# Closing residual rows of a transformer layer: additions on GpSimd, squares by quarters, a last tile in two halves

### What does this kernel compute?

```python
def _rmsnorm(x, g, eps=RMS_EPS):
    y = x * lax.rsqrt(jnp.mean(x * x, axis=-1, keepdims=True) + eps)
    return y * g

for l in range(DEPTH):                      # DEPTH 1, D_MODEL 2048, SEQ 8192, D_FF 5632
    h = _rmsnorm(x, pre_mix_g[l])
    ...                                     # differential attention and gMLP, output projection: mix
    x = x + _rmsnorm(mix, post_mix_g[l])
    h = _rmsnorm(x, pre_ffn_g[l])
    f = (jax.nn.silu(h @ w_gate[l]) * (h @ w_up[l])) @ w_down[l]
    x = x + _rmsnorm(f, post_ffn_g[l])      # the change is in this line
```

### What was edited?

GpSimd adds the residual for tiles 0 to 6 and for the first 1024 columns of tile 7; VectorE adds the other 1024. A square is taken of each quarter row after its accumulation, and a short reduction adds up the four sums. Tile 7 is scaled in two halves and stored in two.

```diff
     def _(e):                                   # SyncE
-        for t in range(NT - NGU, NT):
+        for t in range(NT - NGU, NT - 1):
             e.wait_ge(y_ready, t + 1)
             e.dma_start(out=out_d[t * 128:(t + 1) * 128, :], in_=acc[t]).then_inc(y_out, 16)
-        e.wait_ge(y_out, 16 * NT)
+        t = NT - 1
+        e.wait_ge(y_ready, NT)
+        e.dma_start(out=out_d[t * 128:(t + 1) * 128, 0:1024], in_=acc[t][:, 0:1024]).then_inc(y_out, 16)
+        e.wait_ge(y_last, 1)
+        e.dma_start(out=out_d[t * 128:(t + 1) * 128, 1024:D], in_=acc[t][:, 1024:D]).then_inc(y_out, 16)
+        e.wait_ge(y_out, 16 * (NT + 1))
...
     def _(e):                                   # GpSimd, after its last load
+        for t in range(NT):
+            n = D if t < NT - 1 else 1024
+            e.wait_ge(y_scaled, t + 1)
+            e.wait_ge(x1_in[t % NGU], 16 * (t // NGU + 1))
+            e.tensor_tensor(acc[t][:, 0:n], acc[t][:, 0:n], x1b[t % NGU][:, 0:n], ALU.add).then_inc(y_ready, 1)
...
         for t in range(NT):                     # ScalarE
-            e.wait_ge(dn_acc, 32 * (NG - 2) + 4 * (t + 1))
-            e.activation(gsq_f, acc[t], AF.Square, accum_out=smc(160 + t)).then_inc(f_ssq, 1)
+            for n in range(4):
+                e.wait_ge(dn_acc, 32 * (NG - 2) + 4 * t + n + 1)
+                e.activation(gsq_f[:, n * 512:(n + 1) * 512], acc[t][:, n * 512:(n + 1) * 512], AF.Square,
+                             accum_out=smc(96 + 4 * t + n)).then_inc(f_ssq, 1)
...
         def final_norm(t):                      # VectorE
             rs = smc(168 + t)
-            e.wait_ge(f_ssq, t + 1)
+            e.wait_ge(f_ssq, 4 * t + 4)
+            chain(e.reduce_sum(smc(160 + t), smc(96 + 4 * t, 4), AX.X))
             e.tensor_scalar(rs, smc(160 + t), 1.0 / D, RMS_EPS, ALU.mult, ALU.add).then_inc(f_var, 1)
             e.wait_ge(f_std, t + 1)
             chain(e.reciprocal(rs, rs))
-            chain(e.scalar_tensor_tensor(acc[t], acc[t], rs, g4b, ALU.mult, ALU.mult))
+            if t < NT - 1:
+                e.scalar_tensor_tensor(acc[t], acc[t], rs, g4b, ALU.mult, ALU.mult).then_inc(y_scaled, 1)
+                return
+            lo, hi = slice(0, 1024), slice(1024, D)
+            e.scalar_tensor_tensor(acc[t][:, lo], acc[t][:, lo], rs, g4b[:, lo], ALU.mult, ALU.mult).then_inc(y_scaled, 1)
+            chain(e.scalar_tensor_tensor(acc[t][:, hi], acc[t][:, hi], rs, g4b[:, hi], ALU.mult, ALU.mult))
             e.wait_ge(x1_in[t % NGU], 16 * (t // NGU + 1))
-            e.tensor_tensor(acc[t], acc[t], x1b[t % NGU], ALU.add).then_inc(y_ready, 1)
+            e.tensor_tensor(acc[t][:, hi], acc[t][:, hi], x1b[t % NGU][:, hi], ALU.add).then_inc(y_last, 1)
```

More of the change, by code:

```diff
@@ L282, in build_nc @@
     x1_in = [sem("x1_in%d" % i) for i in range(NGU)]
+    y_scaled = sem("y_scaled")
     y_ready = sem("y_ready")
+    y_last = sem("y_last")
     y_out = sem("y_out")
```

### Where does the old version spend its time?

How to read it: one execution, slowest core, us unless ns; L and a number is a source line. 1 busy time by engine, 2 the same in 40 slices (tenths; PEclk the granted TensorE clock), 3 DMA queues, 4 the chain that set the end, 5 groups by cost and what they waited for, 6 DMA issues and landing times.

```text
span 3163.1 us, 52431 instructions; the slowest of 8 cores (3143.7 to 3163.1 us)
## 1 busy us (share of the span) xinstructions
PE 2929.9 (93%) x20100; PEld 1469.9 (46%) x20100; DVE 1455.4 (46%) x2234; ACT 1260.5 (40%) x1522; POOL 122.6 (4%) x214
## 2 busy tenths in 40 slices
PE   3366899999999998999999999989999999999996
PEld 1123355555555454555555555544444444444442
DVE  4425256565655548644444444477233333333327
ACT  1145455555655555555555555544100000000002
POOL 0000000000000000000000000030000000000000
PEclk9678899999999999999999999999999999999998
DMA  9662367677757745232323232454754444444425
GB/s 196 133 108 62 92 126 170 121 166 126 175 118 154 110 91 124 52 70 62 72 66 67 67 68 55 86 122 160 135 92 80 80 80 80 78 71 73 72 64 190
DMA packets 85585, 325.33 MB, mean 103 GB/s; under 512 B 24544, under 2 KB 43232, under 8 KB 57568
## 3 DMA queue, kind: packets, MB, share of 16 engines
q0 software_dynamic: 24912, 220.47, 38.0%
q1 hardware_dynamic: 58704, 88.93, 10.2%
q10 hardware_dynamic: 1728, 12.58, 1.2%
HBM read 447.98 MB, written 21.00 MB: 148 GB/s over the span
## 4 chain that ended last, share of the span: by engine, by line
PE 85%; DVE 5%; DMA 4%; issue 2%; ACT 2%; SPq 1%; POOL 0%; another core or an unknown queue 0%; DVEq 0%; ACTq 0%; POOLq 0%
PE ps L696 14%; PE ps L693 14%; PE ps L727 14%; PE ps L804 10%; PE ps L812 10%; PE ps L827 10%; PE ps L712 8%; PE ps L776 3%; PE ps L667 2%; PE ps L654 1%; DMA wq<-w_q 1%; DMA r_scr<-r 1%; DMA xtokb<-x_all 1%; DMA qT<-ksta 1%; DVE oacc L1312 0%
## 5 line engine op out<-in xcount | busy, mean ns | idle before, releaser
L997 ACT ACTIVATE Ea<-ps 128x1024 bf16<-128x1024 f32 x512 | 496.3, 1022 | 370.4 <-PE ps L713 367.8
L997 ACT ACTIVATE Eb<-ps 128x1024 bf16<-128x1024 f32 x512 | 496.2, 1022 | 346.2 <-PE ps L713 346.2
L1283 DVE TENSOR_TENSOR oacc<-ps,oacc 128x774 f32<-128x774 f32 x240 | 230.7, 961 | 139.7 <-PE ps L727 131.8
L696 PE MATMUL ps<-wv,xTb 128*128 128x512 bf16 x1024 | 246.3, 383 | 8.6 <-issue 8.4
L693 PE MATMUL ps<-xTb,wk 128*128 128x512 bf16 x1024 | 246.9, 385 | 5.3 <-DVE rt L1257 3.4
L696 PE MATMUL ps<-wv,xTa 128*128 128x512 bf16 x1024 | 241.9, 380 | 5.9 <-DVE Vpa L1268 4.2
L693 PE MATMUL ps<-xTa,wk 128*128 128x512 bf16 x1024 | 242.0, 380 | 0.0
L1040 ACT ACTIVATE sgta<-ps 128x512 f32<-128x512 f32 x44 | 26.3, 597 | 518.0 <-PE ps L804 517.9
L1445 DVE TENSOR_TENSOR acc<-ps,acc 128x512 f32<-128x512 f32 x288 | 196.8, 690 | 52.2 <-DVE acc L1445 32.1
L827 PE MATMUL ps<-wda,acta 128*128 128x512 bf16 x768 | 173.6, 382 | 0.0
L804 PE MATMUL ps<-h2Ta,gub 128*128 128x512 bf16 x704 | 166.3, 379 | 2.4 <-ACT h2Ta L1033 1.2
(11 more groups left out here) (253 smaller groups left out, 3630.3 us busy)
## 6 DMA issues: line engine op xcount, KB each, us to landing
gub<-w_gate_up POOLq DMA_DIRECT2D x44, 1024.0 KB, 10.7
xTb<-xT POOLq DMA_DIRECT2D x16, 2048.0 KB, 22.4
xTa<-xT POOLq DMA_DIRECT2D x15, 2048.0 KB, 16.4
xtoka<-x_all POOLq DMA_DIRECT2D x26, 1024.0 KB, 7.7
xtokb<-x_all POOLq DMA_DIRECT2D x26, 1024.0 KB, 7.5
wda<-w_down POOLq DMA_DIRECT2D x12, 1024.0 KB, 17.8
wdb<-w_down POOLq DMA_DIRECT2D x10, 1024.0 KB, 18.8
wo<-w_out POOLq DMA_DIRECT2D x4, 2048.0 KB, 17.0
```

The costliest lines, as they stand in the source:

```text
L696: ins = e.matmul(ps[:, bank, :], X[:, k, (u - 4) * 128:(u - 3) * 128], wv[:, k, :], start=k == 0, stop=k == KC - 1)
L997: e.activation(Eb[s // 2 % 2][:, 2 * (s % 2) + i, :], ps[:, 2 * i:2 * i + 2, :].rearrange("p a b -> p (a b)"), AF.Exp, scale=0.125).then_i ...
L1283: e.tensor_tensor(o2, p2, o2, ALU.add)
```

### What were the times without the change?

| | |
|---|---|
| median of 3 runs | 3159.3 us (3158.13 to 3283.12) |
| profiled execution, its own time | 3164.64 us |
| its span (slowest core; cores 3143.7 to 3163.1) | 3163.1 us |
| TensorE / VectorE / ScalarE / GpSimd busy | 2929.9 / 1455.4 / 1260.5 / 122.6 us |
| time that TensorE waited for an accumulation, 3080 to 3164 us | 8.3 us, 6 times |
| last stretch, 3140 to 3149 us: TensorE / VectorE busy | 4.85 / 7.32 us of 9 |

### Faster or slower?

About level: a run takes 0.37% less time than it did.

The kernel with the change took 3148.45 us (median), the kernel before, on the same chip, 3161.86. The ratio is 0.9963, 95% interval 0.9951 to 0.9975: 0.37% faster, 11.7 us of 3159.3, where about 16 had been forecast. The medians are over all executions; the ratio compares only those in which no half of the chip ran at a lower granted clock (up to 3673 us in the change).

What follows compares the result with a forecast made beforehand. VectorE was taken to bound the closing pass, and TensorE after the change. The pass saving of 14.6 us and a tail of about 11 us instead of 12.1 made about 16 us less: 3143 us, range 3137 to 3150.

Steps and rivals of the forecast that it cites:

- VectorE sets the pace of the closing pass, and relieved of 2.29 us a tile it no longer does: Closing pass, from tile 1: moving seven tiles' 2.29 us additions to GpSimd lets TensorE pace, 6.91 us a tile, not 9.03.
- The pass ends 14.6 us sooner: Closing pass: the last two products' accumulations are done at about 3136.4 us instead of 3151.0.
- GpSimd adds a row in 4.2 us and VectorE keeps 6.1 us of work, each less than a tile's 6.91, so TensorE sets the pace: Closing pass, per tile: 4.2 us for 2048 columns on GpSimd; VectorE's accumulation 2.5, scaling 2.35, small steps and waits 1.2.
- If GpSimd's additions stop VectorE altogether, a tile costs 11.2 us and the kernel is slower: Closing pass, strongest way to a slower time: 2.2 us more for each of seven tiles, kernel about 3178 us.
- If the engines hold each other up over SBUF, up to 3 us return: Tail: GpSimd still adds tile 6 when the last tile's scaling begins; mutual hold-up over SBUF costs up to 3 us.
- A tail of about 11 us, against 12.1 before: From the last accumulations to the span's end: about 11 us instead of 12.1.
- The quarter square saves about 1.2 us in the tail, and the reduction gives back 0.25: Tail: squaring a quarter row instead of 1.91 us saves about 1.2 us; joining the quarters costs 0.25.
- The half store saves perhaps 0.5 us: Tail, last store: storing half takes perhaps 0.5 us less.
- The work is shared by halves on two engines, 3.6 us instead of 4.8: Tail, last tile: scaling and adding by halves on two engines takes some 3.6 us instead of 4.8.

### Why was the prediction right in the pass and wrong in the tail?

The change took 11.7 us off the kernel (ratio 0.9963); some 16 us had been forecast. **The main cause is that the residual additions left VectorE, so that TensorE could run through the closing pass:** from the pass's first accumulation to its last it took 56.5 us instead of 71.8. With the additions of seven tiles moved to GpSimd, and nothing else changed, it took 56.2; with the quarter squares and the halved last tile but all additions on VectorE, 67.2. What follows the last accumulation, the tail, took 15.7 us instead of 12.1, and there the forecast failed.

- *VectorE sets the pace of the closing pass, and relieved of 2.29 us a tile it no longer does.* Right. A tile fell from 9.03 to 6.89 us, and TensorE's wait for accumulations (8.3 us) vanished. Its granted clock was 1.00 over the pass (2.4 GHz) where it had been 0.94: before, behind two of its six waits, there were stretches of some 2 us at 0.50, the lower level of 1.2 GHz.
- *The pass ends 14.6 us sooner.* Nearly right, 15.4, but partly by luck, since two errors offset each other: the count began from the pass's second accumulation instead of the first (1.7 us too little gain), and tile 6's scaling, ahead of the last two accumulations, was held for 1.15 us.
- *GpSimd adds a row in 4.2 us and VectorE keeps 6.1 us of work, each less than a tile's 6.91, so TensorE sets the pace.* The outcome was right, with some luck in the reason. The addition took 4.53 us, but because VectorE's scaling stood until it ended, the two times had to be added and not compared one by one: 4.53 us and the 2.36 us until the next addition make 6.89, which fitted by 0.02 us. The Trainium skill (GPSIMD Engine Reference, section 3.1 Elementwise — side-by-side cycle accounting) gives 4497 ns for an addition of this size; the trace agrees (4.50 to 4.53 us).
- *If GpSimd's additions stop VectorE altogether, a tile costs 11.2 us and the kernel is slower.* This did not happen. The accumulations, which read one of their inputs from PSUM, took 2.47 us for four beside a running addition as they did without one (2.48).
- *If the engines hold each other up over SBUF, up to 3 us return.* They do, and this belonged in the sum in full, with no "if". Whenever an operation of VectorE with two SBUF inputs met a running addition of GpSimd, the later one stood until the other ended. In the pass this cost no more than the 1.15 us at tile 6. In the tail VectorE's last addition ended 7.05 us after the scaling began; the free operations (1.27, 1.27, 0.17 and 1.2) make 3.9, so 3.1 us were lost. With the scaling's factor read from PSUM (the gain left out), and thus one SBUF input, the scaling of a row took 2.35 us beside a running addition instead of 3.50, the pass fell from 56.5 to 55.3 us and the tail from 15.7 to 13.6. The Trainium skill (SBUF — State Buffer, section Who interferes with whom) states that a VectorE instruction with two SBUF inputs contends with a GpSimd instruction that reads SBUF, and calls the contention for the ports that they share an exclusive lock. The runs agree (3.50 us against 2.35).
- *A tail of about 11 us, against 12.1 before.* This is the step that failed: 15.7 were measured. Its terms add up to some 9.5 us, and only half of the 3 us for SBUF was put on top. Besides, a whole term was missing: GpSimd's closing DRAIN, which ends only 7.5 us after GpSimd's last addition. Before the change it had ended some 120 us before the program did. The change gave GpSimd the last tile's first half, and so a last addition ending at 3139.2; SyncE was done at 3143.3, and the program ended at 3147.0, some 3.4 us later than the stores needed. That the DRAIN alone does this was shown in the kernel before: a single 0.19 us addition on GpSimd behind everything else lengthened the tail from 12.1 to 15.9 us. With the measured terms the sum closes: 12.1, less 1.0 for the squares, 0.9 for the halves as free operations and 1.0 for the half store, plus 3.1 held and 3.4 for the DRAIN, is 15.7.
- *The quarter square saves about 1.2 us in the tail, and the reduction gives back 0.25.* Right: 2.01 us from the last accumulation to the scaling instead of 3.02.
- *The half store saves perhaps 0.5 us.* It saved 1.0 (2.5 us of waiting instead of 3.5), but the DRAIN ended later than the store.
- *The work is shared by halves on two engines, 3.6 us instead of 4.8.* Wrong in sign: 7.05 us. With the last tile's four half operations on VectorE alone and nothing on GpSimd after tile 6, the tail took 11.4 us, 4.3 less than in the change.

So the parts are worth, in the sum of pass and tail: before 83.9 us; additions moved alone 68.6; the change as made 72.2; the change with the last tile back on VectorE 67.9. The last tile's half on GpSimd gave back what the rest of the tail had saved, and more. These sums agree on the cores to about 0.6 us; the whole kernel's ratios of the three (0.9951, 0.9963, 0.9942) have intervals that overlap, so that in whole times the order of the three is not shown.

### What carries over to other kernels?

Moving elementwise work from a VectorE that sets the pace to an idle GpSimd pays where GpSimd's slower operation still fits into a step, together with the VectorE operation that must take turns with it (here 4.53 + 2.36 us of 6.91): 15 us for seven additions. But end GpSimd's work early: the last rows before a program's end belong on VectorE, since GpSimd's last operation must be over 7.5 us before the end that one hopes for. And before sharing one tile among the two engines, count the SBUF inputs: VectorE's operations with two ran only in turn with GpSimd's additions, those with one input in PSUM ran beside them.

### What did the hardware show that was not expected?

GpSimd's DRAIN at the program's end ended about 7.5 us after its last operation, in five kernels, whatever the size of that addition: 0.19, 2.3, 3.19 or 4.50 us long, 1 to 2048 columns, with and without VectorE beside it. Behind weight loads, as in the kernel before, it took 18.52 us. What it waits for no run here shows. ScalarE's took 0.21 us and SyncE's 0.007, and VectorE's ended with its last operation. The view of waits put this down to TensorE's queue; only the instructions of the last line, engine by engine, showed whose it was.
